# Strassen's scheme for the value projection of self attention

## The diff under test

Tokens are taken in five pairs of tiles, and weights in two halves of 256 columns. With features cut in two halves as well, each pair is a 2 by 2 problem that takes seven products of four matmuls, each 256 columns wide, instead of two tiles of eight matmuls with 512 columns. GpSimd forms four sums of weights once and four sums of tokens for each pair. ScalarE copies three products of each pair to SBUF, while the bank goes on accumulating; VectorE adds those to the other banks and writes `V`.

```diff
             mixes = Count(pool, sem["pool_sums"])
+            pool.wait_ge(sem["wv_in"], 16)
+            pool.wait_ge(sem["hz_ready"], HG)
+            half_sum(mixes, VD1, WV[:, 0:4, 256:512], WV[:, 0:4, 0:256], ALU.subtract)
+            mixes.wait()
+            half_sum(mixes, VD2, WV[:, 4:KD, 256:512], VD1, ALU.subtract)
+            half_sum(mixes, VD3, WV[:, 4:KD, 256:512], WV[:, 0:4, 256:512], ALU.subtract)
+            mixes.wait()
+            half_sum(mixes, VD4, WV[:, 4:KD, 0:256], VD2, ALU.subtract)
+            for i in range(PAIRS):
+                a1, a2, b1, b2 = (UT[:, k:k + 4, tiles[t]] for t in (2 * i, 2 * i + 1) for k in (0, 4))
+                s1, s2, s3, s4 = VROWS[i % 2]
+                if i >= 2:
+                    pool.wait_ge(sem["v_mm"], seven_done(i - 2, G3, PAIRS))
+                half_sum(mixes, s1, b1, b2, ALU.add)
+                mixes.wait()
+                half_sum(mixes, s2, s1, a1, ALU.subtract)
+                half_sum(mixes, s3, a1, b1, ALU.subtract)
+                mixes.wait()
+                half_sum(mixes, s4, a2, s2, ALU.subtract)
...
             wait("wv_in", 16)
-            for t in range(NT):
-                if t >= 2:
-                    wait("v_ready", t - 1)
-                product(PS[:, 6 + t % 2, :], [(UT[:, k, tiles[t]], WV[:, k, :]) for k in range(KD)]).then_inc(sem["v_mm"], 1)
+
+            def value_product(i, which):
+
+                (a1, a2), (b1, b2) = ([UT[:, k:k + 4, tiles[t]] for k in (0, 4)] for t in (2 * i, 2 * i + 1))
+                s1, s2, s3, s4 = VROWS[i % 2]
+                l, r, bank = {G1: (a1, WV[:, 0:4, 0:256], 5 + i % 2), G2: (a2, WV[:, 4:KD, 0:256], 7),
+                              G3: (s4, WV[:, 4:KD, 256:512], 0), G4: (b2, VD4, 5 + i % 2), G5: (s1, VD1, 0),
+                              G6: (s2, VD2, 5 + i % 2), G7: (s3, VD3, 5 + i % 2)}[which]
+                if which == G1 and i >= 2:
+                    wait("v_ready", x1_done(i - 2, C21))
+                if which == G2 and i:
+                    wait("v_ready", x1_done(i - 1, C11))
+                if which == G5:
+                    wait("v_ready", x1_done(i - 1, C12)) if i else wait("raw_qk", 1)
+                if which == G6:
+                    wait("pool_sums", 4 * (i + 2))
+                    wait("inv_used", HG + 3 * i + 1)
+                if which == G7:
+                    wait("inv_used", HG + 3 * i + 2)
+                if which == G4:
+                    wait("inv_used", HG + 3 * i + 3)
+                if which == G3:
+                    wait("v_ready", x1_done(i, C22))
+                for k in range(4):
+                    last = pe.matmul(PS[:, bank, 0:256], l[:, k, :], r[:, k, :], start=(k == 0 and which in (G1, G2, G5)),
+                                     stop=(k == 3), skip_group_check=which in (G3, G4, G6, G7))
+                last.then_inc(sem["v_mm"], 1)
+
+            for i in range(PAIRS):
+                value_product(i, G1)
+                if i:
+                    value_product(i - 1, G4)
+                    value_product(i - 1, G3)
+                value_product(i, G2)
+                value_product(i, G6)
+                value_product(i, G5)
+                value_product(i, G7)
+            value_product(PAIRS - 1, G4)
+            value_product(PAIRS - 1, G3)
             wait("q_roped", 3)
             wait("k_roped", 3)
-            wait("v_ready", NT)
+            wait("v_ready", 4 * PAIRS)
...
-            for t in range(NT):
-                act.wait_ge(sem["v_mm"], t + 1)
-                act.copy(V[:, t, :], PS[:, 6 + t % 2, :]).then_inc(sem["v_ready"], 1)
+
+            def value_kept(i, n, which):
+
+                act.wait_ge(sem["v_mm"], seven_done(i, which, PAIRS))
+                if i:
+                    act.wait_ge(sem["v_ready"], x1_done(i - 1, (C11, C12, C22)[n]))
+                act.copy(VKEPT[n], PS[:, 5 + i % 2, 0:256]).then_inc(sem["inv_used"], 1)
+
+            for i in range(PAIRS):
+                value_kept(i, 0, G1)
+                value_kept(i, 1, G6)
+                value_kept(i, 2, G7)
...
+            def value_sum(i, which):
+
+                t, n = 2 * i + (which in (C21, C22)), int(which in (C12, C22))
+                dst = V[:, t, n * 256:(n + 1) * 256]
+                bank = {C11: 7, C12: 0, C21: 5 + i % 2, C22: 0}[which]
+                dve.wait_ge(sem["v_mm"], seven_done(i, {C11: G2, C12: G3, C21: G4, C22: G5}[which], PAIRS))
+                if which == C21:
+                    dve.tensor_copy(dst, PS[:, bank, 0:256]).then_inc(sem["v_ready"], 1)
+                else:
+                    kept = {C11: 0, C12: 1, C22: 2}[which]
+                    dve.wait_ge(sem["inv_used"], HG + 3 * i + kept + 1)
+                    dve.tensor_tensor(dst, PS[:, bank, 0:256], VKEPT[kept], ALU.add).then_inc(sem["v_ready"], 1)
+
+            for i in range(PAIRS):
+                if i:
+                    value_sum(i - 1, C21)
+                    value_sum(i - 1, C12)
+                value_sum(i, C11)
+                value_sum(i, C22)
+            value_sum(PAIRS - 1, C21)
+            value_sum(PAIRS - 1, C12)
             for u in range(UNITS):
                 maxima(u)
```

More of the change, by code:

```diff
@@ L219, in encoder_kernel @@
         WV, COS, SIN = at(120, KD, HY), at(136, LP), at(140, LP)
+        VD1, VD2, VD4, VD3 = at(194, 4, 256), at(198, 4, 256), at(184, 4, 256), WV[:, 0:4, 256:512]
+        VROWS = [[at(60 + 8 * b + 2 * j, 4, P) for j in range(4)] for b in range(2)]
+        VKEPT = [at(188 + j, 256) for j in range(3)]
         PP = [[at(120 + 8 * i + 4 * c, LP) for c in range(2)] for i in range(2)]
@@ L410, in x1_done @@
             return which - 1 if i == 0 else 2 + 4 * (i - 1) + which + 1
+        VALUE_SUMS = 4 + 4 * PAIRS
         def gate_cols(n):
@@ L1023, in gate_product @@
                         wait(f"mg_in_{B % 2}", 64 * (B // 2 + 1))
-                        wait("pool_sums", 4 * (B + 1))
+                        wait("pool_sums", VALUE_SUMS + 4 * (B + 1))
                     if g >= 2:
@@ L1121, in row_product @@
                 if which == G6:
-                    wait("pool_sums", 4 * KD + 4 * (i + 2))
+                    wait("pool_sums", VALUE_SUMS + 4 * KD + 4 * (i + 2))
                     wait("wo_kept", 3 * i + 1)
@@ L1223, in cross_values @@
                     last.then_inc(sem["xo_mm"], 1)
-            XO_SUMS = 4 * KD + 4 + 4 * PAIRS
+            XO_SUMS = VALUE_SUMS + 4 * KD + 4 + 4 * PAIRS
             def out_product(i, which):
```

## The program it belongs to

```python
u = rmsnorm(x, P['norm_mix'][l])
proj = u @ P['w_in'][l]                      # 1024 -> 5120 columns
q, k, v, hy, gates = jnp.split(proj, [o1, o2, o3, o4], axis=-1)
v = v.reshape(B, L, N_ATT_HEADS, ATT_V_DIM)  # 4 heads x 128 = 512 columns
a = diff_attention(q, k, v, lam)             # two softmax maps per head
```

## Where the time went without the edit

| what | before |
|---|---|
| time, median of 3 (lowest to highest) | 2723.1 us (2722.93 to 2724.97) |
| profiled execution, time and span | 2724.25 us, 2722.4 us |
| TensorE busy | 2612.6 us, 96% |
| VectorE, ScalarE, GpSimd busy | 880.2, 419.6, 252.8 us |
| chain that ended last | TensorE 89%, VectorE 8%, ScalarE 1%, issue 1% |
| granted TensorE clock, mean | 0.988 |

### Profiler output for the unedited kernel

The page is one execution under the profiler, slowest core; times in us unless marked ns, Lnnn a source line. Parts: engine busy times, 40 slices in busy tenths (PEclk is TensorE's granted clock), DMA queues, the critical chain, the costliest instruction groups (busy, mean ns, idle before and its releaser), DMA issues.

```text
span 2722.4 us, 29612 instructions
## 1 busy us (share of the span) xinstructions
PE 2612.6 (96%) x12223; PEld 1753.9 (64%) x12223; DVE 880.2 (32%) x1531; ACT 419.6 (15%) x951; POOL 252.8 (9%) x270
## 2 busy tenths in 40 slices
PE   7999899999989999999999999968999999999997
PEld 4554454465567777764454476436888788788876
DVE  5566724166773111134200044371111111111112
ACT  3120000144451101102100022110000000000002
POOL 0120100000001001042000002000100110010001
PEclk9999999999999999999999999988999999999999
DMA  4110211000001010041011100237787787778776
GB/s 157 31 50 0 91 54 31 0 8 9 1 24 47 24 47 24 24 170 31 31 47 46 62 32 9 85 124 274 251 281 250 245 276 269 261 239 275 249 263 247
DMA packets 189937, 315.76 MB, mean 116 GB/s; under 512 B 6122, under 2 KB 69951, under 8 KB 189216
## 3 DMA queue, kind: packets, MB, share of 16 engines
q1 hardware_dynamic: 181952, 292.87, 31.1%
q0 software_dynamic: 7904, 21.76, 3.1%
HBM read 288.40 MB, written 26.21 MB: 116 GB/s over the span
## 4 chain that ended last, share of the span: by engine, by line
PE 89%; DVE 8%; ACT 1%; issue 1%; DMA 0%; POOL 0%; POOLq 0%; DVEq 0%; SPq 0%; ACTq 0%
PE banks L750 60%; PE banks L1042 9%; PE banks L941 5%; PE banks L1131 4%; PE banks L1256 3%; PE banks L961 2%; PE banks L1409 2%; DVE arena L1941 2%; PE banks L976 1%; PE banks L766 1%; PE banks L1379 1%; DVE arena L2325 0%; DVE arena L2328 0%; DVE arena L1798 0%; DVE att L2041 0%
## 5 line engine op out<-in xcount | busy, mean ns | idle before, releaser
L750 PE MATMUL banks<-arena 128*128 128x160 f32 (+3 forms) x8054 | 1747.6, 378 | 23.4 <-ACT arena L1480 8.0
L750 PEld LDWEIGHTS banks<-arena 128*128 128x128 f32 x8054 | 1244.2, 191 | 532.7 <-issue 475.7
L1042 PE MATMUL banks<-arena 128*128 128x320 f32 x896 | 243.5, 433 | 2.6 <-DVE arena L2077 2.1
L636 POOL TENSOR_TENSOR arena<-arena 128x512 f32<-128x512 f32 (+1 forms) x72 | 109.6, 1534 | 1292.4 <-DMA arena<-in_w_br_hyena 750.0
L1042 PEld LDWEIGHTS banks<-arena 128*128 128x128 f32 x896 | 169.7, 190 | 72.5 <-issue 2.3
L2406 DVE TENSOR_TENSOR arena<-arena,banks 128x160 f32<-128x160 f32 x128 | 41.1, 321 | 521.9 <-ACT arena L1720 489.4
L1720 ACT ACTIVATE arena<-banks 128x160 f32<-128x160 f32 x120 | 36.5, 304 | 764.7 <-PE banks L750 764.7
L941 PE MATMUL banks<-arena 128*128 128x512 f32 (+1 forms) x384 | 142.7, 521 | 2.5 <-DVE arena L1981 2.5
L1131 PE MATMUL banks<-arena 128*128 128x512 f32 x280 | 122.6, 593 | 0.7 <-ACT arena L1620 0.7
L2041 DVE TENSOR_REDUCE att<-banks 128x1 f32<-128x1024 f32 (+1 forms) x80 | 81.4, 1059 | 125.4 <-PE banks L961 125.4
L941 PEld LDWEIGHTS banks<-arena 128*128 128x128 f32 x384 | 70.5, 190 | 55.4 <-issue 52.4
(11 more groups left out here) (245 smaller groups left out, 1550.4 us busy)
## 6 DMA issues: line engine op xcount, KB each, us to landing
arena<-in_w_exp_gate SPq DMA_DIRECT2D x32, 2048.0 KB, 7.9
arena<-in_w_exp_up SPq DMA_DIRECT2D x32, 2048.0 KB, 12.8
arena<-in_w_exp_down SPq DMA_DIRECT2D x32, 2048.0 KB, 18.2
arena<-in_w_in SPq DMA_DIRECT2D x36, 512.0 KB, 4.1
arena<-in_x_prompt SPq DMA_DIRECT2D x8, 1024.0 KB, 8.3
residual_rows<-arena SPq DMA_DIRECT2D x10, 512.0 KB, 2.6
normed_rows<-arena SPq DMA_DIRECT2D x10, 512.0 KB, 2.6
arena<-residual_rows SPq DMA_DIRECT2D x5, 1024.0 KB, 15.3
```

What stands on the lines that cost most here:

```text
L636: done.inc(pool.tensor_tensor(out, l, r, op))
L750: last = pe.matmul(out, l, r, start=(n == 0), stop=(n == len(pairs) - 1))
L1042: last = pe.matmul(PS[:, 3 * (g % 2) + bank, 0:GN], l[:, k, :], r[:, k, :], start=(k == 0 and which in (G1, G2, G5)), stop=(k == 3), skip_ ...
```

## A guess before measuring

TensorE was taken to bound the kernel at the value projection, whose 68.67 us would fall to an estimated 60.4 us, 8.2 us less, with perhaps 0.6 us of handover showing. The forecast was 2715.5 us, range 2713.5 to 2719.5 us.

## On the chip

Change in run time: -0.18%.

The changed kernel took 2721.36 us in the median of 20 runs (2718.89 to 2725.08), the kernel before 2725.97 us in 20 runs (2722.69 to 2730.30). The medians differ by 4.61 us. The ratio is 0.9982 with a 95% interval of 0.9976 to 0.9989, which is 4.9 us less, between 3.0 and 6.5 us. So the kernel is faster, clear of the noise, but by 0.18%, about three fifths of the 7.6 us that were forecast; a change within 0.2% had been given a chance of 0.12. The kernel before is also 2.87 us slower in this median than in the median of three from which the forecast started.

A forecast was written before the change was run, and what follows sets the result against it.

The forecast's parts named there:

- What bounds the stage, and the price of the narrower matmuls: Value projection: TensorE bounds it; 280 passes at 0.216 us, about 60.4 us, replace 160 at 0.429 us, 8.2 us less.
- The handovers: Between the seven products: hidden, but two may show; last pair's fourth product waits for ScalarE's copy, with signals perhaps 0.6 us.
- the last sum: End of the value stage: VectorE's last sum takes the place of ScalarE's last copy, which about balances.
- GpSimd and VectorE: Beside the value stage: GpSimd's weights and two pairs done at about 449 us, VectorE's rotation at 463.04 us, both in time.
- The rival that was named: Value stage: GpSimd's sums twice as slow beside VectorE, each sixth product waiting about 3 us; about 2730 us; slower given 0.03.
- the first one: Value projection to first scores: TensorE bounds the kernel there, so time taken out, 8.2 us by estimate, comes off the end.

## Review

### Why the prediction was wrong

The change is worth 7.66 us where it acts, and 4.37 us of that are lost in the stage behind it in the trace, because the shorter value stage moves a wait of TensorE to a time at which the granted clock falls to 1.2 GHz. 7.66 - 4.37 = 3.29 us is left, within the measured 3.0 to 6.5 us. The forecast of 2715.5 us missed 2721.36 us by 5.86 us: 2.99 us is gain that didn't come (4.61 us between the medians in place of 7.6 us), and 2.87 us is the starting point, which was too low. Either miss alone would have left the time inside the forecast range of 2713.5 to 2719.5 us.

- What bounds the stage, and the price of the narrower matmuls: right. An estimate of 60.4 us for the 280 passes stands against 56.99 + 3.72 = 60.71 us; the old ones took 68.67 us.
- The handovers: right. About 0.6 us were expected for the last pair's wait for ScalarE, of which 0.37 us came from a row and the signals' share from none, and 0.46 us came; the last sum, which was to balance ScalarE's last copy, left a gap of 0.68 us in place of 0.83 us. The forecast of about 7.6 us for the stage met 7.66 us, so closely by some luck, as the passes came 0.3 us dearer and the two handovers as much cheaper.
- GpSimd and VectorE: right. GpSimd was to be done with two pairs at about 449 us and was at 449.56 us; a later pair took 5.18 us and held nobody up. The rival that was named, twice slower sums on GpSimd with TensorE waiting for them, did not come.
- The step that failed is the first one: "TensorE time taken out there should come off the end". It took the stages behind for rigid. They are not: the clock was granted in full through attention before (1.00) and not after (a mean of 0.80 in 17 us at its start, of 0.91 in 19 us at its end). Eight passes of scores took 3.78 us there in place of 1.99 us, though TensorE had waited the same 3.65 us ahead of them in both kernels. Attention, from the first scores to the first gates, took 286.07 us in place of 281.70 us.
- That the instant decides was shown from both sides. One more matmul of 0.86 us ahead of the value stage of the changed kernel, its result not used, kept the clock up and gave a ratio of 0.9971 (0.9959 to 0.9982) to the kernel before, with attention back at 281.7 us. Three of them in the kernel before, 2.58 us of work, brought the falls there and made its ratio 1.0020 (1.0011 to 1.0029), with attention at 286.1 us. By the traces they should cost 2.58 + 4.42 = 7.0 us, which is a ratio of 1.0026 and lies in that interval. With the 3.65 us wait of the changed kernel filled by four matmuls of which nobody uses the result, attention took 281.69 us too.
- The starting point was the second miss: the forecast was taken off the median of three runs that lay within about 2 us, 2723.1 us, and the median of 20 runs of the same kernel was 2725.97 us. All the runs of the kernel before spread from 2721.6 to 2730.3 us.

What stays open is how often the falls come. One execution of the changed kernel was traced, and two of the kernel before. The mean clock of the changed kernel was 0.986 or 0.987 in all 20 runs, which fits falls in each of them. In 10 of 28 runs of the kernel before it was 0.985 to 0.987 as well, and no trace shows where it fell in those; if attention is the place, the kernel before pays at times too, and the medians would differ by more than 3.29 us, as they do.

Why that instant and not another is only argued. All eight traces (two of the kernel before, one of the changed kernel, five of the two with matmuls added or GpSimd's later sums held back) have an earlier fall near 315 us (0.91 from 290 to 330 us in each), and TensorE begins the value stage (the matmuls put ahead of it included) 134.7 to 134.9 us after the clock has risen from it. The first scores come 204.3 to 204.4 us after that rise in the three traces of the old stage which show no fall, and 196.7 to 196.8 us after it in the two traces of the new one that do; at 197.6 us, with one matmul more, there was none, and at 206.9 us, with three in the old stage, there was. With the wait of the new stage filled they came at 196.6 us and nothing fell, so the idle wait is needed as well as the instant. So what follows that rise comes at nearly the same distance from it in every trace of a kernel. That this earlier rise is what sets the instant is argued from these distances; no run took it away.

### What to carry to other kernels

A stage that is made shorter moves every later wait of TensorE, and a wait can turn from harmless to costly without a change in its length, as those of 3.65 and 2.16 us did here: compare the granted clock by stretch, and the duration of an unchanged stage, before taking a local gain as the final one. Work put into the wait kept the clock up there in the traced run, though not in the later merge of the same run; a delay tuned to the instant, like the one matmul here, may fail with the next change. A difference of a few microseconds needs the run-to-run spread of the kernel before: three runs within about 2 us of each other had a median 2.87 us below that of twenty.

### What the runs showed of the hardware

- Doing 0.86 us more work on TensorE ahead of the value stage went with an attention stage 4.4 us shorter, 281.67 us in place of 286.07 us, and a mean granted clock of 0.988 in place of 0.986 in the traced runs.
- A wait of 3.65 us brought a fall of the clock in three traces and none in three others. The fall at the end of attention came at a wait of 2.16 us, which the kernel before has too, without a fall.
- The falls at the start and at the end of attention, some 235 us apart, came both or not at all in the eight traces.
- A VectorE sum of two tiles in SBUF took 2.84 us beside GpSimd's sums and 0.68 us without them. In the last merge such a sum took 4.6 to 4.7 us in the three traces in which it began 0.09 to 0.18 us after GpSimd's first sum, and 0.42 to 0.43 us in the five in which it began up to 0.57 us before it. The value sums, which read one operand from PSUM, kept 0.42 us throughout. The Trainium skill ("SBUF — State Buffer", Who interferes with whom) says that a VectorE instruction with two SBUF inputs contends with a GpSimd one that reads SBUF, and that whoever starts first blocks the other; on VectorE's side these traces agree, and what GpSimd loses was not measured.
